# An mLSTM layer's keys, values and gate rows turned by VectorE, its decode memories made by ScalarE and VectorE, and a reordered opening

## The chip, the cores and the metric

The program runs on one core of a Trainium2 chip. The metric is the device time of one execution in microseconds (us). TensorE (PE, with its weight loads PEld) multiplies matrices into PSUM, VectorE (DVE), ScalarE (ACT) and GpSimd (POOL) work on SBUF and PSUM, and SyncE (SP) issues the large weight loads. Each engine runs its own list of instructions in order; they wait for each other by semaphores.

## The reference

A two-layer decoder takes one step for a prompt of 512 tokens and 8 decode samples (T = 520 columns, D = 1024 features). Layer 0 mixes tokens with an mLSTM of 4 heads (keys of 128, values of 256), layer 1 with window attention; each layer then has a gated ConvFFN and a per-layer embedding. Only layer 0's mixer is touched, and the first norm:

```python
proj = rmsnorm(x) @ w_in              # q, k, v, o and 8 gate columns
# prompt, in chunks: C_new = w_old * C + sum_s w_s * k_s v_s^T
s = (q @ k.T) * exp(d - m_t)          # decays from running sums and maxima of the gates
num = w_inter * (q @ C) + s @ v
h = num / maximum(abs(qn), exp(-m_t))
y = (sigmoid(o) * h) @ w_out
# each of the 8 samples has a matrix memory of its own, of which one step is taken:
C = w_old * C + w_new * k v^T;  n = w_old * n + w_new * k;  num = q @ C
```

## The kernel before, in words

Activations are feature major: a tile is 128 features by 520 tokens. A float32 product is made of three reduced ones: `xH` and `wH` are rounded by ACT (`high`, L736), `xL` and `wL` are what rounding left, by DVE (`low`, L1852). A chunk (L1176) is 128 output features: 8 steps `k` of 6 matmuls (two token halves by three products). DVE reads each finished chunk from PSUM and scales it by the norm (`scaled_read`, L1902). Raw weights come on SP's queue, one 512 KB load a chunk, through a ring of three slots.

**Stages.** `kv` has 12 chunks (4 of keys, 8 of values), `qo` 12 (4 of queries, 8 of output gates); then the mLSTM core (L1436 to L1462: `scores`, `outer`, `values`, `turn_numerators`), the `mout` projection, and the rest of both layers. The order on each engine is written out by hand: one loop over the chunks of a stage for PE, one for ACT (L871) and one for DVE (L2002, L2128), POOL's list from L623.

**Opening.** Six warming matmuls (L1289), then chunks 0 and 1 of `kv` side by side as x arrives (`first_tiles`, L1255). Then PE sums the squares for the norm in groups (L1301), makes gate products (`gate_parts`, L1241), adds the groups that DVE copied (L1310), and goes on with chunk 2, between whose first and second step the gate rows are gathered (L1317).

**In `qo`.** Chunks 0 to 3 hold transposes of the 12 key and value tiles on PE between their products (`turn_tile`, L1326: 5 a tile, into PSUM; DVE L2029 and ACT L850 copy the result), and chunk 1 the gate columns too (L1337). `mask`, `stack_keys` and `stack_values` on DVE split the samples' keys and values; after each of chunks 4 to 11 comes `sample_products` (L1362): four matmuls that make a sample's outer product in PSUM, and `memory_query` (L1353) of the sample before it. DVE's `new_memory` (L2064) adds outer product and old memory. POOL stores each memory, scales a head's keys, and loads the memory two samples on into the same of two buffers (L655 to L667).

## Time and profile before

| | us |
|---|---|
| median of 3 runs (1314.55 to 1314.82) | 1314.68 |
| the profiled execution, whole | 1314.32 |
| its span, first to last instruction | 1312.5 |
| PE busy in the span | 1304.9 |
| DVE busy | 856.1 |
| ACT busy | 583.2 |
| POOL busy | 68.0 |

The profile has the span, 1.8 us less than the execution's own time. A busy PE here means an instruction in flight; matmuls overlap, so that the time that one takes on the path is the distance from its start to the next start. TensorE's granted clock was 0.999 of full speed over the span.

### The profile page before, as it was taken

To read this page: it belongs to the slowest core of one execution; us is meant where nothing else is said; L and a number is where in the kernel's file an instruction comes from. 1 tells how busy PE (TensorE), PEld (TensorE's weight loads), DVE (VectorE), ACT (ScalarE), POOL (GpSimd) and SP (SyncE) were. 2 spreads that over 40 slices of the span, in tenths; PEclk is the share of its full clock that TensorE was granted. 3 is DMA by queue.
4 is the path that set the end of the run, shared out by engine and by line. 5 is a ranking of instruction groups with operands and counts; after the bars stand their busy time and mean duration, and the time that the engine had idled before them with its cause. 6 is when DMAs were issued, how large, how long until landed. Compare 5 with 4: busy or idle time off the path is not lost.

```text
span 1312.5 us, 25501 instructions
## 1 busy us (share of the span) xinstructions
PE 1304.9 (99%) x10940; PEld 1270.3 (97%) x10940; DVE 856.1 (65%) x1554; ACT 583.2 (44%) x1033; POOL 68.0 (5%) x104
## 2 busy tenths in 40 slices
PE   9999999999999999999999999999999999999998
PEld 8999989999999999999999987999999999999998
DVE  6437676887777775222887788698777777432385
ACT  5222354654444443222755768554444444322371
POOL 1110331000000000000012010000000000000000
PEclk9999999999999999999999999999999999999999
DMA  5543732223233234222414232221232233322231
GB/s 176 168 108 99 239 113 79 84 66 96 84 95 97 84 95 134 89 89 83 145 33 160 83 98 79 83 79 42 91 97 92 86 98 105 116 89 89 77 130 66
DMA packets 35089, 131.64 MB, mean 100 GB/s; under 512 B 4228, under 2 KB 4812, under 8 KB 34688
## 3 DMA queue, kind: packets, MB, share of 16 engines
q1 hardware_dynamic: 29520, 111.33, 26.5%
q0 software_dynamic: 5024, 18.05, 4.4%
q8 instruction: 86, 1.41, 0.4%
q10 hardware_dynamic: 432, 0.64, 0.2%
q14 instruction: 27, 0.22, 0.0%
HBM read 121.08 MB, written 10.05 MB: 100 GB/s over the span
## 4 chain that ended last, share of the span: by engine, by line
PE 96%; DVE 2%; ACT 2%; issue 0%; POOL 0%; DVEq 0%; ACTq 0%; POOLq 0%
PE tile L1159 24%; PE tile L1161 24%; PE tile L1163 24%; PE tile L1169 4%; PE tile L1170 4%; PE tile L1171 4%; PE tile L1674 1%; PE side L1169 1%; PE side L1170 1%; PE side L1171 1%; DVE wL L1857 0%; PE side L1289 0%; ACT xH L768 0%; PE side L1334 0%; ACT wH L741 0%
## 5 line engine op out<-in xcount | busy, mean ns | idle before, releaser
L741 ACT ACTIVATE wH<-raw 128x1024 fp32r<-128x1024 f32 (+1 forms) x190 | 210.7, 1112 | 381.1 <-DMA raw<-in_w_up 149.1
L1159 PE MATMUL tile<-xH,wH 128*128 128x260 f32 x1800 | 364.4, 283 | 0.0
L1163 PE MATMUL tile<-xH,wL 128*128 128x260 f32 x1800 | 362.7, 283 | 0.0
L1161 PE MATMUL tile<-xL,wH 128*128 128x260 f32 x1800 | 362.2, 283 | 0.0
L1857 DVE TENSOR_TENSOR wL<-raw,wH 128x1024 fp32r<-128x1024 f32 (+1 forms) x190 | 246.1, 1296 | 154.4 <-ACT wH L741 150.2
L1159 PEld LDWEIGHTS tile<-xH,wH 128*128 128x128 f32 x1800 | 277.3, 189 | 3.2 <-DVE kvq L1905 2.6
L1163 PEld LDWEIGHTS tile<-xH,wL 128*128 128x128 f32 x1800 | 277.5, 188 | 0.0
L1161 PEld LDWEIGHTS tile<-xL,wH 128*128 128x128 f32 x1800 | 276.8, 188 | 0.0
L1905 DVE SCALAR_TENSOR_TENSOR u<-tile,rstd 128x520 f32<-128x520 f32 x96 | 67.1, 699 | 122.8 <-PE tile L1163 122.7
L1159 PE MATMUL tile<-hidH,wH 128*128 128x260 f32 x616 | 124.3, 283 | 0.0
L1163 PE MATMUL tile<-hidH,wL 128*128 128x260 f32 x616 | 123.8, 282 | 0.0
L1161 PE MATMUL tile<-hidL,wH 128*128 128x260 f32 x616 | 123.8, 282 | 0.0
L1169 PE MATMUL tile<-xH,wH 128*128 128x260 f32 x400 | 116.0, 290 | 0.1
L1170 PE MATMUL tile<-xL,wH 128*128 128x260 f32 x400 | 113.1, 283 | 0.0
L1171 PE MATMUL tile<-xH,wL 128*128 128x260 f32 x400 | 112.8, 282 | 0.0
L1161 PEld LDWEIGHTS tile<-hidL,wH 128*128 128x128 f32 x616 | 95.1, 188 | 0.0
L1163 PEld LDWEIGHTS tile<-hidH,wL 128*128 128x128 f32 x616 | 94.9, 188 | 0.0
L1159 PEld LDWEIGHTS tile<-hidH,wH 128*128 128x128 f32 x616 | 94.8, 188 | 0.0
L1169 PEld LDWEIGHTS tile<-xH,wH 128*128 128x128 f32 x400 | 75.3, 188 | 2.8 <-issue 2.3
L1170 PEld LDWEIGHTS tile<-xL,wH 128*128 128x128 f32 x400 | 75.2, 188 | 0.3
L1171 PEld LDWEIGHTS tile<-xH,wL 128*128 128x128 f32 x400 | 75.3, 188 | 0.0
L959 ACT ACTIVATE cv<-u,taps 128x520 f32<-128x520 f32 x44 | 36.2, 822 | 47.7 <-DVE u L1905 47.2
(462 smaller groups left out, 1895.8 us busy)
## 6 DMA issues: line engine op xcount, KB each, us to landing
raw<-in_w_up SPq DMA_DIRECT2D x88, 512.0 KB, 3.6
raw<-in_w_down SPq DMA_DIRECT2D x32, 704.0 KB, 4.1
raw<-in_w_ple SPq DMA_DIRECT2D x16, 512.0 KB, 5.3
raw<-in_w_qo SPq DMA_DIRECT2D x12, 512.0 KB, 3.6
raw<-in_w_qkv SPq DMA_DIRECT2D x12, 512.0 KB, 3.6
raw<-in_w_kv SPq DMA_DIRECT2D x10, 512.0 KB, 3.6
cring<-in_c_in POOLq DMA_DIRECT2D x8, 512.0 KB, 4.5
out_c_s<-cring POOLq DMA_DIRECT2D x8, 512.0 KB, 3.6
```

Source lines behind the costliest of these rows:

```text
L741: nc.scalar.activation(wH[j][:, 0:n], raw[j][:, 0:n], ACT.Copy).then_inc(s_high, 1)
L959: nc.scalar.activation(dst[:], u[:, r, 2:], ACT.Identity, bias=taps[:, r, 3:4], scale=taps[:, r, 2:3]).then_inc(s_ca, 1)
L1159: nc.tensor.matmul(out[:, q, 0:HT], wh, x[0][:, k, tokens(q)], start=first, stop=False)
L1161: nc.tensor.matmul(out[:, q, 0:HT], wh, x[1][:, k, tokens(q)], start=False, stop=False)
L1163: mm = nc.tensor.matmul(out[:, q, 0:HT], wl, x[0][:, k, tokens(q)], start=False, stop=last)
L1169: nc.tensor.matmul(out, wh, x[0][:, k, tokens(q)], start=first, stop=False)
L1170: nc.tensor.matmul(out, wh, x[1][:, k, tokens(q)], start=False, stop=False)
L1171: return nc.tensor.matmul(out, wl, x[0][:, k, tokens(q)], start=False, stop=last)
L1674: nc.tensor.matmul(banks[half][:, e, at0 + 2 * HD - HD * m + k0:at0 + 3 * HD], queries[r, gp, m * P:m * P + P], qk[r, gp // 2, k0:HD * m + ...
L1857: nc.vector.tensor_tensor(wL[j][:, 0:n], raw[j][:, 0:n], wH[j][:, 0:n].bitcast(F32), ALU.subtract).then_inc(s_low, 1)
L1905: nc.vector.scalar_tensor_tensor(out=halves(dst), in0=bank(stage, c)[0:rows, :, 0:HT], scalar=scale, in1=halves(rstd[0:rows, :]), op0=ALU. ...
```

## The change

VectorE turns keys, values and gate rows itself, with 32 x 32 block transposes from SBUF to SBUF: `turn_blocks` takes 32 features of four tiles and 128 of the prompt's 512 tokens a call, 16 calls for each of three groups of four tiles, spread over the iterations of `kv` (5 to 11) and `qo` (0 to 6); `rows_to_columns` does the gate rows. PE's `turn_tile` and `gate_columns`, the copies after them and the split stacks are gone. The samples' rates go through a small DRAM tensor (`s_rows`) and are spread over the partitions by the load back; the samples' values are turned by one call (`vturn`), go through another (`v_rows`) into four partition groups, and `stream_shuffle` spreads one sample's values over all partitions (`spread_values`). ACT multiplies them by the keys (`outer_product`), DVE adds the old memory one chunk earlier than before, and PE keeps `memory_query` alone, after step `QUERIED` = 6 of a chunk. In the opening, DVE adds up the squares (`s_sqadd`), PE's grouped sum is gone, chunk 2 is begun earlier, and step 2 of chunk 0 is drawn forward. Its core:

```diff
+            nc.gpsimd.memset(cv[0:32, :], 0.0).then_inc(s_rows0, 1)
+            nc.gpsimd.memset(u[0:32, 1, :], 0.0).then_inc(s_rows0, 1)
+            nc.gpsimd.memset(vrows[:], 0.0).then_inc(s_zero, 1)
...
+            pool.wait_ge(s_rexp, 1)
+            pool.dma_start(g.s_rows, srow[:].rearrange("n a b -> n (a b)")).then_inc(s_rst, 16)
+            pool.wait_ge(s_rst, 16)
+            pool.dma_start(sbc[:].rearrange("p n a b -> p (n a b)"),
+                           g.s_rows.rearrange("n k -> (n k)").unsqueeze(0).to_broadcast([P, NH * 3 * DEC])
+                           ).then_inc(s_rates, 16)
+            pool.wait_ge(s_zero, 1)
+            pool.wait_ge(s_vturn, 1)
+            for a in range(4):
+                pool.dma_start(g.v_rows.rearrange("b (i a f) -> b i a f", a=4, f=32)[:, :, a, :],
+                               vturn[32 * a + 32 - DEC:32 * a + 32]).then_inc(s_vst, 16)
+            pool.wait_ge(s_vst, 16 * 4)
+            for a in range(4):
+                pool.dma_start(vrows[32 * a:32 * a + DEC, :], g.v_rows).then_inc(s_vrow, 16)
...
+                    pool.wait_ge(s_turned, 1)
...
-                if k in (1, 2):
-                    first_high(k - 1, 0)
+                if k in (1, 3):
+                    first_high(k // 2, 0)
...
+                if c == 4:
+                    act.wait_ge(s_rows, 1)
+                    nc.scalar.activation(srow[:], srow[:], ACT.Exp).then_inc(s_rexp, 1)
+                    nc.scalar.activation(erow, brow[:], ACT.Exp, scale=-1.0).then_inc(s_rexp, 1)
+                if c == 8:
+                    act.wait_ge(s_dml, 1)
+                    nc.scalar.activation(wcol[:], wcol[:], ACT.Exp).then_inc(s_wcol, 1)
+            def outer_product(b):
+                if b == 0:
+                    act.wait_ge(s_kw1, 1)
+                act.wait_ge(s_vbc, b + 1)
+                for n in range(NH):
+                    row = vbc[:, b % 2, n * DV:(n + 1) * DV]
+                    last = nc.scalar.activation(row, row, ACT.Copy, scale=ntmp[:, 0, n, b:b + 1])
+                last.then_inc(s_outer, 1)
...
             for c in range(COUNT["qo"]):
-                if c < NH:
-                    for i in range(3 * c, 3 * c + 3):
-                        if i % 2:
-                            turn_read(i)
                 high(*ahead("qo", c + 2))
-                if c == 4:
-                    act.wait_ge(s_dml, 1)
-                    nc.scalar.activation(wcol[:], wcol[:], ACT.Exp).then_inc(s_wcol, 1)
+                if 3 <= c < 3 + DEC:
+                    outer_product(c - 3)
...
+                pe.wait_ge(s_xh, 3)
+                first_product(0, 2, wH, xH)
+                first_product(0, 2, wL, xH)
+                pe.wait_ge(s_xr, 2)
+                first_product(0, 1, wH, xL)
                 pe.wait_ge(s_high0, 2)
                 for k in range(2):
                     first_product(1, k, wH, xH, start=k == 0)
-                pe.wait_ge(s_xr, 2)
-                first_product(0, 1, wH, xL)
+                pe.wait_ge(s_xr, 3)
+                first_product(0, 2, wH, xL)
...
-            for k in range(2, KT):
+            first_chunk(1, 2, 3)
+            for k in range(3, KT):
...
-            pe.wait_ge(s_const, 16)
-            pe.wait_ge(s_sq, KT)
-            for q in range(2):
-                for k in range(KT):
-                    j = k % 4
-                    mm = nc.tensor.matmul(sums[32 * j:32 * j + 32, q, 0:HT], ones[:, 0:32], squares[:, k, tokens(q)],
-                                          start=(k < 4), stop=(k >= 4), skip_group_check=True)
-            mm.then_inc(s_part, 1)
             pe.wait_ge(s_wg, 1)
             for k in range(KT):
                 mm = gate_parts(k)
             mm.then_inc(s_part, 1)
-            pe.wait_ge(s_partr, 1)
+            weights_ready(2)
+            first_chunk(2, 0, 2)
+            pe.wait_ge(s_const, 16)
+            pe.wait_ge(s_gpart, 1)
+            pe.wait_ge(s_sqadd, 1)
             for q in range(2):
-                mm = nc.tensor.matmul(sums[:, q, 0:HT], ones, acc[:, tokens(q)], start=True, stop=True)
+                mm = nc.tensor.matmul(sums[:, q, 0:HT], ones, squares[:, 0, tokens(q)], start=True, stop=True)
             mm.then_inc(s_squ, KT)
-            weights_ready(2)
-            pe.wait_ge(s_gpart, 1)
-            first_chunk(2, 0, 1)
+            first_chunk(2, 2, 5)
             pe.wait_ge(s_root, 1)
             for q in range(2):
                 mm = nc.tensor.matmul(sums[0:GROWS, q, 0:HT], gatein[:, GIN + q * GROWS:GIN + (q + 1) * GROWS], gpart[:],
                                       start=True, stop=True)
             mm.then_inc(s_gsum, 1)
-            first_chunk(2, 1, KT)
+            first_chunk(2, 5, KT)
...
+            def sample_norms():
+
+                pe.wait_ge(s_prod, 1)
+                nc.tensor.matmul(side[:, 0, 0:NH * DEC], ones, ntmp[:, 1].rearrange("p n b -> p (n b)"),
+                                 start=True, stop=True).then_inc(s_qns, 1)
 
             for c in range(COUNT["qo"]):
                 free_after("qo", c)
                 if c == 0:
                     pe.wait_ge(s_root, 1)
-                if c < NH:
-                    def turning(k):
-                        if c == 0 and k == 1:
-                            pe.wait_ge(s_read, READ0["qo"])
-                        if k in (1, 3, 5):
-                            turn_tile(3 * c + k // 2)
-                        if c == 1 and k % 2 == 0:
-                            gate_columns(k // 2)
-
-                    chunk("qo", c, X, between=turning)
-                else:
-                    chunk("qo", c, X)
-                    sample_products(c - NH)
+                def querying(k):
+                    if c >= NH and k == QUERIED:
+                        memory_query(c - NH)
+                    if c == 6 and k == QUERIED:
+                        sample_norms()
+
+                chunk("qo", c, X, between=querying)
...
...
+            dve.wait_ge(s_sq, KT)
+            chain.did(nc.vector.tensor_tensor(squares[:, 0:4, :], squares[:, 0:4, :], squares[:, 4:8, :], ALU.add))
             low("kv", 2)
-            dve.wait_ge(s_part, 1)
-            nc.vector.tensor_copy(halves(acc[:]), sums[:, :, 0:HT]).then_inc(s_partr, 1)
+            dve.wait_ge(s_dve, chain.n)
+            chain.link(nc.vector.tensor_tensor(squares[:, 0:2, :], squares[:, 0:2, :], squares[:, 2:4, :], ALU.add))
+            nc.vector.tensor_tensor(squares[:, 0, :], squares[:, 0, :], squares[:, 1, :], ALU.add).then_inc(s_sqadd, 1)
             low("kv", 3)
...
+            def turn_blocks(group, n0, n1):
+
+                for n in range(n0, n1):
+                    a, b = divmod(n, 4)
+                    rows, features = slice(32 * b, 32 * b + 32), slice(32 * a, 32 * a + 32)
+                    if group == 0:
+                        dst = ktok[rows, :, :, features].rearrange("p j n f -> p n j f")
+                        src = kvq[features, 0:NH, 0:SEQ].rearrange("p n (j b t) -> p b n j t", b=4, t=32)[:, b]
+                    else:
+                        i, m = 4 * group, 2 * (group - 1)
+                        dst = vtok[rows, :, m:m + 2, 0:2 * P].rearrange("p j n (h a f) -> p a n h j f", h=2, f=32)[:, a]
+                        src = kvq[features, i:i + 4, 0:SEQ].rearrange("p (n h) (j b t) -> p b n h j t", h=2, b=4, t=32)[:, b]
+                    last = nc.vector.transpose(dst, src)
+                if n1 == 16:
+                    last.then_inc(s_turned, 1)
+
+            def rows_to_columns(out, rows):
+
+                blocks = rows.rearrange("p (j b t) -> p j b t", b=4, t=32)
+                for b in range(4):
+                    last = nc.vector.transpose(out[32 * b:32 * b + 32], blocks[:, :, b, :])
+                last.then_inc(s_cols, 1)
...
+                    rows_to_columns(acol_wide, cv[0:32, 0:SEQ])
+                if c == 6:
+                    dve.wait_ge(s_rexp, 2)
+                    rows_to_columns(ecol_wide, u[0:32, 1, 0:SEQ])
+                if c == 5:
+                    turn_blocks(0, 0, 5)
+                if c == 6:
+                    turn_blocks(0, 5, 8)
+                if c == 7:
+                    column_shifts()
+                    turn_blocks(0, 8, 12)
+                if c == 8:
+                    turn_blocks(0, 12, 16)
+                    turn_blocks(1, 0, 1)
+                if c > 8:
+                    turn_blocks(1, 5 * (c - 9) + 1, 5 * (c - 9) + 6)
+            nc.vector.transpose(vturn[:], kvq[:, NH:3 * NH, T - 32:T]).then_inc(s_vturn, 1)
...
-                    mask(b + 1)
-                dve.wait_ge(s_outer, b + 1)
                 if b >= 2:
                     dve.wait_ge(s_snum, b - 1)
                 nc.vector.tensor_tensor(qmask[:, b % 2], kvq[:, 3 * NH:4 * NH, SEQ:T],
                                         eye[:, b * DEC:(b + 1) * DEC].unsqueeze(1).to_broadcast([P, NH, DEC]),
                                         ALU.mult)
+                dve.wait_ge(s_outer, b + 1)
                 dve.wait_ge(s_cin[b % 2], 16 * (b // 2 + 1))
                 for n in range(NH):
                     last = nc.vector.scalar_tensor_tensor(
                         out=cring[:, b % 2, n, :], in0=cring[:, b % 2, n, :], scalar=sbc[:, n, 0, b:b + 1],
-                        in1=side[:, n // 2, (n % 2) * DV:(n % 2 + 1) * DV], op0=ALU.mult, op1=ALU.add)
+                        in1=vbc[:, b % 2, n * DV:(n + 1) * DV], op0=ALU.mult, op1=ALU.add)
                 last.then_inc(s_cnew, 1)
...
+            def spread_values(b):
+                if b == 0:
+                    dve.wait_ge(s_vrow, 16 * 4)
+                if b >= 2:
+                    dve.wait_ge(s_cnew, b - 1)
+                nc.vector.stream_shuffle(vbc[:, b % 2, :], vrows[:], [b] * 32).then_inc(s_vbc, 1)
+
+            wold, wnew = sbc[:, :, 0, :], sbc[:, :, 1, :]
+
+            def sample_keys():
+                dve.wait_ge(s_rates, 16)
+                nc.vector.tensor_tensor(ntmp[:, 0], kvq[:, 0:NH, SEQ:T], wnew, ALU.mult).then_inc(s_kw1, 1)
+                dve.wait_ge(s_kw1, 1)
+                chain.link(nc.vector.tensor_tensor(nst[:], nst[:], wold, ALU.mult))
+                chain.link(nc.vector.tensor_tensor(nst[:], nst[:], ntmp[:, 0], ALU.add))
+
...
+            def sample_norms():
+                nc.vector.tensor_tensor(ntmp[:, 1], nst[:], kvq[:, 3 * NH:4 * NH, SEQ:T], ALU.mult).then_inc(s_prod, 1)
...
             for c in range(COUNT["qo"]):
-                if c < NH:
-                    for i in range(3 * c, 3 * c + 3):
-                        turn_read(i)
+                if c == COUNT["qo"] - 1:
+                    dve.wait_ge(s_snum, DEC)
+                    nc.vector.tensor_copy(stok[:], sums[0:STOK, 1, 0:DV]).then_inc(s_stok, 1)
                 scaled_read("qo", c, kvq[:, c + 3 * NH if c < NH else c, :], scale=DK_SCALE if c < NH else 1.0)
...
+                if 3 <= c < 3 + DEC:
+                    new_memory(c - 3)
+                if 2 <= c < 2 + DEC:
+                    spread_values(c - 2)
+                if c == 0:
+                    sample_keys()
+                    turn_blocks(2, 0, 3)
                 if c == 1:
-                    gate_columns()
-                    stack_keys()
-                if c in (2, 3):
-                    stack_values(c - 2)
+                    turn_blocks(2, 3, 8)
+                if c == 2:
+                    turn_blocks(2, 8, 11)
                 if c == 3:
-                    mask(0)
-                if c == 4:
-                    column_shifts()
+                    turn_blocks(2, 11, 12)
+                if c in (5, 6):
+                    turn_blocks(2, 2 * c + 2, 2 * c + 4)
+                if c == 3:
+                    sample_norms()
+                if c == 7:
+                    norm_inverses()
                 if c in (4, 7):
                     diag(c // 7)
-                if c >= NH:
-                    new_memory(c - NH)
```

## Rows read from the trace of the kernel before

**Rows 1.** The page, parts 1 and 4: busy time; the chain's shares.

```profile
PE 1304.9 (99%) x10940; PEld 1270.3 (97%) x10940; DVE 856.1 (65%) x1554; ACT 583.2 (44%) x1033; POOL 68.0 (5%) x104
...
PE 96%; DVE 2%; ACT 2%; issue 0%; POOL 0%; DVEq 0%; ACTq 0%; POOLq 0%
```

**Rows 2.** Windows: stretch, length, busy us of each engine, clock, DMA, GB/s.

```profile
48.00:82.60 34.60, 34.60 (x290) 34.60 (x290) 11.56 (x12) 7.50 (x7) 2.13 (x4) 1.00 0.39 122
...
122.20:170.40 48.20, 48.20 (x414) 44.80 (x414) 32.01 (x67) 16.36 (x25) 13.61 (x19) 1.00 0.66 218
```

**Rows 3.** Timeline of DVE in `kv`: start, us, what, [idle before].

```profile
53.79 0.70 DVE L1905 SCALAR_TENSOR_TENSOR kvq<-tile,rstd 128x520 f32<-128x520 f32 x1 [3.81 <-PE tile L1163]
54.53 1.23 DVE L1857 TENSOR_TENSOR wL<-raw,wH 128x1024 fp32r<-128x1024 f32 x1
59.56 0.70 DVE L1905 SCALAR_TENSOR_TENSOR kvq<-tile,rstd 128x520 f32<-128x520 f32 x1 [3.81 <-PE tile L1163]
```

**Rows 4.** Timeline of DVE: reads of `kv` 11, `qo` 5, 6, 11.

```profile
82.62 0.70 DVE L1905 SCALAR_TENSOR_TENSOR kvq<-tile,rstd 128x520 f32<-128x520 f32 x1 [3.81 <-PE tile L1163]
...
128.48 0.70 DVE L1905 SCALAR_TENSOR_TENSOR kvq<-tile,rstd 128x520 f32<-128x520 f32 x1 [0.76 <-PE tile L1163]
...
135.47 0.70 DVE L1905 SCALAR_TENSOR_TENSOR kvq<-tile,rstd 128x520 f32<-128x520 f32 x1 [2.30 <-PE tile L1163]
...
170.40 0.70 DVE L1905 SCALAR_TENSOR_TENSOR kvq<-tile,rstd 128x520 f32<-128x520 f32 x1 [2.70 <-PE tile L1163]
```

**Rows 5.** Timeline of PE: end of `qo`, a wait in the core.

```profile
170.20 0.63 PE L1369 MATMUL side<-vmask,kst 72*128 72x256 f32 x4
170.76 0.62 PE L1357 MATMUL sums<-cring,qmask 128*8 128x256 f32 x8
171.31 2.05 PE L1400 MATMUL tile<-kvq 128*128 128x128 f32 x16
...
181.45 1.10 PE L1412 MATMUL sums<-vtok,ktok 128*128 128x257 f32 x4 [0.40 <-ACT ytok L859]
```

**Rows 6.** Timeline of the opening, PE, with the squares on DVE.

```profile
6.58 0.75 PE L1252 MATMUL tile<-xH,wH 128*128 128x260 f32 x2
...
9.94 0.40 PE L1159 MATMUL tile<-xH,wH 128*128 128x260 f32 x2
...
14.24 1.91 DVE L1956 TENSOR_TENSOR kvq<-h 128x520 f32<-128x520 f32 x3
...
18.63 1.96 PE L1301 MATMUL sums<-kvq,const 128*32 128x260 f32 x32
...
20.41 1.94 PE L1245 MATMUL side<-h,wg 128*32 128x260 f32 x32
...
22.28 1.14 PE L1310 MATMUL sums<-acc,const 128*128 128x260 f32 x4
...
24.38 1.07 PE L1317 MATMUL sums<-gpart,front 128*36 128x260 f32 x4 [0.25 <-ACT rstd L824]
...
30.53 0.40 PE L1159 MATMUL sums<-xH,wH 128*128 128x260 f32 x2
```

**Rows 7.** Groups by form: count, busy us, mean ns, idle before.

```profile
L2075 DVE SCALAR_TENSOR_TENSOR cring<-cring,sbc,side 128x256 f32<-128x256 f32 x32 | 13.2, 470 | 0.0
L2061 DVE TENSOR_SCALAR vmask<-vst,const 72x1024 fp32r<-72x1024 f32 x8 | 6.0, 748 | 0.0
...
L2032 DVE COPY ktok<-side 128x512 f32<-128x512 f32 x2 | 1.4, 692 | 3.4 <-PE side L1334 3.3
...
L859 ACT ACTIVATE ytok<-tile,rden 128x256 f32<-128x256 f32 x8 | 3.3, 469 | 4.5 <-DVE rden L2113 4.5
```

**Rows 8.** POOL's stores (L657) and their landing; landing of loads (L667).

```profile
L657 POOL DMA_DIRECT2D out_c_s<-cring x8: 538/546/594, 128.0 to 173.2; - x8
...
DMA to landing us min/median/max: 2.9/3.6/5.8
...
DMA to landing us min/median/max: 3.9/4.4/4.6
```

More of the change, by code:

```diff
@@ L57 @@
 BOTH = 6
+QUERIED = 6
 MOUT_EXTRA = (1, 2, 0, 3, 4)
@@ L237, in build @@
         vtok = ml("vtok", [P, NB, NH, DV + 1])
-        ktoks = at("ktoks", [DEC, NH, P], ml.top)
-        vtoks = at("vtoks", [DEC, NH, DV], ml.top + size([P, NH, P]))
         prob_end = ml.top + size([P, 2, 1280])
@@ L819, in _ @@
             high("kv", 2)
-            act.wait_ge(s_part, 2)
-            nc.scalar.activation(gpart[:], side[:, 0, 0:HT], ACT.Copy).then_inc(s_gpart, 1)
+            act.wait_ge(s_part, 1)
+            nc.scalar.activation(gpart[:], sums[:, 0, 0:HT], ACT.Copy).then_inc(s_gpart, 1)
             high("kv", 3)
@@ L848, in decays @@
                 last.then_inc(s_expd, 1)
-            def turn_read(i):
-                act.wait_ge(s_turn, i + 1)
-                nc.scalar.activation(turned_to(i)[0], side[:, 1, :].rearrange("p (b c) -> p b c", b=NB),
-                                     ACT.Copy).then_inc(s_tra, 1)
             def numerators(n):
@@ L1244, in gate_parts @@
                     j = 2 * (k % 2) + q
-                    mm = nc.tensor.matmul(side[32 * j:32 * j + 32, 0, 0:HT], wg[:, k, :], h[:, k, tokens(q)],
+                    mm = nc.tensor.matmul(sums[32 * j:32 * j + 32, 0, 0:HT], wg[:, k, :], h[:, k, tokens(q)],
                                           start=(k < 2), stop=(k >= KT - 2), skip_group_check=True)
@@ L1323, in _ @@
                 chunk("kv", c, X)
-            def turn_tile(i):
-                if i >= 2:
-                    pe.wait_ge(s_trd if i % 2 == 0 else s_tra, i // 2)
-                if i >= 4 and i % 4 == 0:
-                    pe.wait_ge(s_tsr, i // 4)
-                nc.tensor.transpose(sums[0:DEC, 0, (i % 4) * P:(i % 4 + 1) * P], kvq[:, i, SEQ:T], ident)
-                for b in range(NB):
-                    mm = nc.tensor.transpose(side[:, i % 2, b * P:b * P + P], kvq[:, i, b * P:b * P + P], ident)
-                mm.then_inc(s_turn, 1)
-            def gate_columns(part):
-                if part == 0:
-                    pe.wait_ge(s_rexp, 2)
-                    pe.wait_ge(s_const_rest, 16)
-                b = part
-                nc.tensor.matmul(sums[:, 1, NH * b:NH * b + NH], cv[0:NH, b * P:b * P + P], ident[0:NH, 0:NH],
-                                 start=True, stop=True)
-                nc.tensor.matmul(sums[:, 1, 160 + NH * b:160 + NH * b + NH], erow[:, b * P:b * P + P],
-                                 ident[0:NH, 0:NH], start=True, stop=True)
-                mm = nc.tensor.matmul(sums[:, 1, 32 + 24 * b:56 + 24 * b], sel[:, b, :],
-                                      srow[:].rearrange("k a b -> k (a b)"), start=True, stop=True)
-                if part == NB - 1:
-                    mm = nc.tensor.matmul(sums[0:DEC, 1, 16:16 + NH], srow[:, 1, :], ident[0:NH, 0:NH], start=True, stop=True)
-                    mm.then_inc(s_cols, 1)
             def memory_query(b):
@@ L1360, in memory_query @@
                 mm.then_inc(s_snum, 1)
-            def sample_products(b):
-                if b == 0:
-                    pe.wait_ge(s_tra, 3 * NH // 2)
-                else:
-                    pe.wait_ge(s_cnew, b)
-                pe.wait_ge(s_vm, b + 1)
-                for n in range(NH):
-                    mm = nc.tensor.matmul(side[:, n // 2, (n % 2) * DV:(n % 2 + 1) * DV], kst[:, n, :],
-                                          vmask[:, b % 2, n, :], start=True, stop=True)
-                mm.then_inc(s_outer, 1)
-                if b:
-                    memory_query(b - 1)
+            def sample_norms():
+                pe.wait_ge(s_prod, 1)
+                nc.tensor.matmul(side[:, 0, 0:NH * DEC], ones, ntmp[:, 1].rearrange("p n b -> p (n b)"),
+                                 start=True, stop=True).then_inc(s_qns, 1)
             for c in range(COUNT["qo"]):
@@ L1439, in _ @@
             values(0, 0, 2)
-            memory_query(DEC - 1)
             scores(2)
@@ L1449, in _ @@
             mm.then_inc(s_st_t, 1)
-            pe.wait_ge(s_prod, 1)
-            nc.tensor.matmul(side[:, 0, 0:NH * DEC], ones, ntmp[:, 0].rearrange("p n b -> p (n b)"),
-                             start=True, stop=True).then_inc(s_qns, 1)
             outer(1, 2, NB)
@@ L2000, in shift_rows, with column_shifts @@
                 nc.vector.tensor_scalar(srow[:, 2, :], mout[:, 1:], -1.0, None, ALU.mult).then_inc(s_rows, 1)
+            def turn_blocks(group, n0, n1):
[17 more added lines that the diff above has]
+                last.then_inc(s_cols, 1)
+            def column_shifts():
+                dve.wait_ge(s_cols, 2)
+                dve.wait_ge(s_mspread, 16 * NH)
+                for n in range(NH):
+                    nc.vector.tensor_tensor(wcol[:, 0:NB, n], acol[:, :, n], ends(n), ALU.subtract)
+                    last = nc.vector.tensor_tensor(wcol[:, NB:, n], ends(n)[:, 0:NB - 1], ends(n)[:, 1:NB], ALU.subtract)
+                last.then_inc(s_dml, 1)
             for c in range(COUNT["kv"]):
```

118 lines of the change are left out of this document (32 added, 86 removed).

## The prediction

> **What bounds the kernel now.** I read the page first: PE is busy for 99% of the span, and the chain that ended last lies on PE for 96% of it [rows 1]. So an instruction taken off PE is time taken off, as long as what replaces it keeps up. The windows by stage say who has room [rows 2]: in the later `kv` chunks DVE works 11.6 us of 34.6, ACT 7.5; in `qo` 5 to 11 DVE works 32 of 48. A chunk of `kv` takes 59.56 - 53.79 = 5.77 us, of which DVE waits 3.81 for PE [rows 3]. That is 48 matmuls, so one costs 0.120 us on the path. Reads of finished chunks are the ruler for `qo` [rows 4]: from the read of `kv` 11 to that of `qo` 11 lie 170.40 - 82.62 = 87.78 us, though twelve plain chunks would take 12 x 5.77 = 69.2. The difference, 18.6 us, is what the change goes for: transposes, gate columns and sample products between the products. A last such pair stands behind chunk 11, 171.31 - 170.20 = 1.11 us [rows 5].
>
> **Part 1, the opening on PE.** From the first product to the end of steps 0 and 1 are 9.94 - 6.58 = 3.36 us [rows 6] for 24 matmuls, 2.88 at 0.120: 0.48 is lost to waits for rounded weights and x. The new order has step 2 of chunk 0 ready to fill them. Gain 0.45; bounds 0 and 0.48, and I take the upper side, because xH of step 2 no longer stands behind the second weight half on ACT. From the grouped squares to the first product of chunk 3 lie 30.53 - 18.63 = 11.90 us [rows 6]: squares 20.41 - 18.63 = 1.78, gate parts 22.28 - 20.41 = 1.87, eight steps of chunk 2 at 0.72 = 5.77, and 2.48 of sums, gate rows and waits for DVE and ACT. The first goes. Sum and gate rows are two pairs of fp32 matmuls; the second pair with its waits takes the place of some 0.75 us between steps, the first about 0.65. The new stretch is 1.87 + 5.77 + 1.40 = 9.04. Is DVE in time with its sum? Its squares end at 14.24 + 1.91 = 16.15 [rows 6]. An add of 2080 columns is estimated at 2.3 us by the line through 520 columns at 0.70 and 1024 at 1.23 [rows 3]; then `low` 1.23, an add of 1040 at 1.24, one of 520 at 0.70: about 21.7. PE comes to the wait at 18.6 - 0.45 + 1.87 + 1.44 = 21.5. I charge 0.25. **Opening: 0.45 + 11.90 - 9.04 - 0.25 = 3.1 us.**
>
> **Part 2, `qo` on PE.** Turning, gate columns and the four matmuls of each outer product go; eight `memory_query` stay. One costs between 171.31 - 170.76 = 0.55 [rows 5], behind other fp32 work, and 0.66: chunk 6 took 135.47 - 128.48 = 6.99 [rows 4], 1.22 over 5.77, less 0.56 for the outer product (170.76 - 170.20 [rows 5]). Alone between products it is the second: 8 x 0.66 = 5.3. The moved norms matmul: nothing to 0.66, I take 0.3. New `qo`: 69.2 + 5.3 + 0.3 = 74.8 against 87.78 + 1.11 = 88.9. **Gain 14.1 us.**
>
> **Part 3, the core.** The last `memory_query` leaves it: 0.55. The norms matmul that also leaves stands ahead of a wait of 0.40 for ACT's `ytok` [rows 5], which would only grow: I count nothing for it. Five small DVE steps leave too; they lay beside PE.
>
> **Part 4, what DVE takes on, and its cover.** The trace has no block transpose. Bounds for a call of 512 columns a partition: nothing excludes half of a two-source pass of 1024 elements at two a cycle, as L2061 has it (0.75 us, so 0.37), nor twice the PSUM copy of 512, 1.38. I take that copy, 0.69 [rows 7], as nearest: one source, 512 elements. An iteration of `kv` is then 0.73 read + 1.23 `low` + 5 x 0.69 = 5.4, below 5.77: free. The gate rows' eight calls of 128 columns (0.36 each by the line through 256 columns at 0.47 [rows 7] and 520 at 0.70) lie in iterations 4 and 6, which have room. Iteration 7 has eight column shifts (0.25 each by the same line's foot, 2.0) and four calls, 6.7, which is 0.9 over; the next three give it back at 0.4 each. The shuffle of 1024: 0.75 to 2.46 (L2061 once, `low` twice); I take `low`, 1.23. In `qo` from chunk 4 the period is 5.77 + 0.66 = 6.43. There DVE does read and `low` 1.96, mask 0.18, four additions at 0.41 = 1.65 (13.2 us for 32 [rows 7]; the operand moves from PSUM to SBUF, same size), shuffle 1.23: 5.0; with two calls in iterations 5 and 6, 6.4; iteration 7 with norms and `diag`, about 6.7, 0.3 over. All of it lags behind reads, not ahead of them, and `low` keeps its place behind the read.
>
> The new wait that counts is PE's for `new_memory(b)` inside chunk b + 4: PE stands in it 42 matmuls, 5.04 us, into the chunk; behind it are the rest of that chunk and everything else. DVE has the memory 1.96 + 0.18 + 1.65 = 3.8 us into the chunk. Slack 1.2, so nothing is charged. DVE in turn needs ACT's outer product: raw weights land up to 4.6 us into the chunk before, as POOL's loads of the same size do [rows 8], rounding takes at most `low`'s 1.23, four passes of 256 columns at 0.41 (L859, 3.3 us for eight [rows 7]) make 7.5, and DVE wants it at 6.43 + 2.1 = 8.5.
>
> **Part 5, POOL's list and the transfers.** Ten new DMAs (rates out and in, values four out and four in) stand ahead of `conv_old`, two `v_s` copies and all memory stores. An issue takes 0.55, a landing 2.9 to 5.8 for half a megabyte [rows 8]. The values are turned by about 85 in the new time (`kv` ends near 79.8; the last iteration takes 5.4 and the sample call of 256 columns 0.5); four issues, a landing taken at 2.9, four issues, a landing: 95. The first shuffle wants them after chunk 2, at 79.8 + 17.3 + 2 = 99. POOL is then free for the first store, at 106, after the three copies. Cost nothing; at 5.8 per landing 101, 2 us late on DVE, which the start of the memory chain, at 79.8 + 4 x 5.77 + 3.8, still covers in part. The buffer loop is tighter: a store (0.3 to start, up to 5.8 to land), a load (up to 4.6, 0.6 to issue) are 11.3 [rows 8], and from `new_memory(b)` to the additions of b + 2 there are 2 x 6.43 - 1.65 = 11.2, plus PE's slack of 1.2. At the medians, 3.6 and 4.4, it takes 8.9. No charge.
>
> **The sum.** 3.1 + 14.1 + 0.55 = 17.75. Taken from the profiled execution's own 1314.32 (span 1312.5 and 1.8 around it): 1296.6. The median of the runs shown is 0.36 above that execution, so 1296.9; I give 1297.2, with 0.3 for the small overruns of iterations 7.
>
> **Rivals.** First, **DVE becomes the bound**: transposes on a quarter of the partitions, between different partition groups, could cost 1.38 a call. The calls of `kv` 5 to 11 and `qo` 0 to 3 then come to about 1.96 + 5 x 1.38 = 8.9 a chunk against 5.77; worked through, DVE ends 20 us behind in `kv`, 10 more in `qo`, of which 1.2 is hidden: 28 lost, 1325. Slower starts at about 1.16 us a call. For it: no row shows the instruction. Against: the copy of 512 is 0.69, and a pass over 1024 takes 0.75 to 1.23. The Trainium skill ("VectorE: DVE Perf Modes", Rules for kernel authors) would leave a 128 x 128 transpose to TensorE where PSUM will do as its destination; by that rule the time would not fall. The trace bears it out little: the price on PE is on the path, and DVE waits 3.81 of 5.77 us. The same page's table has 311 ns for a 128 x 128 block transpose in bf16; an estimate from it and its 0.96 GHz clock, 311 + 384/0.96, is 0.71 us for 512 columns, and the sum would be the same.
>
> Second, **the memory buffers become the bound**: with the shorter period the stores and loads crowd (DMA share 0.66 already [rows 2]). If both take half as long again as their slowest, 11.3 becomes 16.5, 4 us over the 12.4 there are, for each of three turns of a buffer: 12 us back, 1309. Against it: the medians make 8.9 and leave 3.5, and the transfers only move nearer by 0.6 us in 7.
>
> Third, **the change does part of what it says**: the opening's gaps stay, because the sum of squares is late (adds at twice the line: 3.6 us more), 3.1 lost: 1300.
>
> **Numbers.** 82% for the forecast with its small losses (a call up to 0.9 us, which costs some 5: 1302.5; a query at 0.55: 0.9 less, and the core's wait for `ytok` shrinking by what DVE no longer does, 1 to 1.5: 1294.7), rival three among them; 7% for rival two between 1303 and 1310; 8% for rival one; 3% for no change by losses that add up. The range is 1294.7 to 1303. A measurement of this kernel tells 0.2%, 2.6 us, from no change: faster 0.89, same 0.03, slower 0.08.
>
> **What would show it.** Reads of `qo` 0 to 4 at 5.77 apart and of 5 to 11 at 6.4; no PE idle in `qo` waiting for DVE's `cring`; transposes of 512 at 0.6 to 0.75; chunk 3 of `kv` starting near 27.5 instead of 30.5. It is wrong if the transposes are over 0.9, if PE waits in `memory_query`, or if the reads of `kv` 5 to 11 drift apart beyond 5.8.

## The result and the profile after

The changed kernel took 1302.94 us in the median of five runs (1302.91 to 1304.31), the kernel before 1314.68 in the median of five (1314.34 to 1314.96): ratio 0.9915, 95% interval 0.9905 to 0.9926. The forecast was 1297.2 with a range of 1294.7 to 1303.0. So the sign was right, and of the 17.5 us that the forecast lies below the median of the kernel before, 11.7 came. The time is at the very end of the range: three of the five runs lie 0.1 us inside it, two 1.2 to 1.3 outside. The five runs lie in two groups, three at 1302.9 (mean granted clock 0.998 to 0.999) and two at 1304.2 to 1304.3 (0.997), and the profiled execution, 1304.2 us with a span of 1302.4, is of the second. So its trace explains an execution that took 1.3 us more than the median.

First the page, parts 1 and 4, against [rows 1]:

```profile
PE 1290.9 (99%) x10790; PEld 1257.8 (97%) x10790; DVE 888.9 (68%) x1597; ACT 593.4 (46%) x1059; POOL 73.7 (6%) x115
...
PE 94%; DVE 2%; ACT 2%; DMA 1%; issue 0%; ACTq 0%; DVEq 0%
```

PE does 14 us less, the span is 10.1 less. And the chain of waits has a new member, DMA with 1%, which had no share before. So a transfer is waited for somewhere, and the question is where.

Three marks on PE cut the span: the first product of `kv` 3, the first matmul of the scores, the first product of `mout`. Before they lie at 30.53 [rows 6], at 171.31 [rows 5] and here:

```profile
198.38 0.47 PE L1169 MATMUL tile<-xH,wH 128*128 128x260 f32 x1
```

After, in the timeline of PE, they lie here:

```profile
28.44 0.40 PE L1174 MATMUL sums<-xH,wH 128*128 128x260 f32 x2
...
161.82 1.95 PE L1375 MATMUL tile<-kvq 128*128 128x128 f32 x16
...
188.27 0.47 PE L1184 MATMUL tile<-xH,wH 128*128 128x260 f32 x1
```

From the start to the first mark 2.09 us are gained (forecast 3.1), from there to the scores 140.78 - 133.38 = 7.40 (forecast 14.1), in the core 27.07 - 26.45 = 0.62 (forecast 0.55); behind it nothing. The sum, 10.11, is the difference of the spans. So most of the missing time lies between `kv` 3 and the scores. Windows of `qo` show where (stretch, length, busy us of PE, PEld, DVE, ACT and POOL with their counts, granted clock, DMA share, GB/s):

```profile
98.00:106.00 8.00, 8.00 (x69) 8.00 (x68) 5.85 (x8) 0.00 (x0) 0.00 (x0) 1.00 1.06 226
...
108.00:110.00 2.00, 0.63 (x6) 0.42 (x4) 1.19 (x2) 2.00 (x5) 0.00 (x0) 1.00 0.07 29
110.00:112.00 2.00, 0.00 (x0) 0.00 (x0) 1.80 (x8) 1.25 (x2) 0.00 (x0) 0.76 0.00 0
112.00:114.00 2.00, 1.93 (x12) 1.09 (x13) 1.96 (x4) 0.73 (x2) 1.58 (x2) 0.50 0.29 119
114.00:116.00 2.00, 2.00 (x11) 2.00 (x10) 1.39 (x3) 0.97 (x3) 0.53 (x2) 0.50 0.63 174
116.00:118.00 2.00, 2.00 (x12) 2.00 (x11) 2.00 (x6) 0.00 (x0) 0.12 (x1) 0.53 0.80 297
118.00:120.00 2.00, 2.00 (x19) 2.00 (x19) 2.00 (x4) 1.33 (x2) 1.29 (x2) 1.00 0.61 242
```

Three things stand here one behind the other: the DMA engines are full for 8 us while ACT does nothing; then PE does nothing for over 3 us; then PE is busy again, but at a granted clock of 0.50, the 1.2 GHz level, and gets 11 or 12 matmuls done in 2 us instead of 19. PE's busy time hides the last: the three windows from 112 to 118 count as work. The chain of waits in that stretch (start, us, what) says what led to what:

```profile
97.83 9.80 DMA raw<-in_w_qo
107.67 0.94 issue
108.62 1.70 ACT vbc L859 x4
110.34 1.68 DVE cring L2048 x4
112.07 1.04 PE sums L1345 x8
...
113.84 0.43 PE tile L1176 x2
```

The raw weights of `qo` 5 take 9.80 us to land. What the chain calls issue, from 107.67 on, is ACT's `high` of these weights. ACT's order has `high` of those weights ahead of the outer product of sample 0, so that product starts at 108.62; DVE's order has `low` of the same weights ahead of the memory update; the memory is there at 112.0, and query 0 on PE has stood waiting. Behind it a pair of products takes 0.43 us, not 0.24. The queue of POOL says who filled the DMA engines; before:

```profile
82.89 3.45 POOL L648 DMA_DIRECT2D out_conv_old<-in_conv_prev  x1 [32.76 <-PE tile L1163]
90.28 0.52 POOL L652 DMA_DIRECT2D out_v_s<-in_vc_in  x1 [3.93 <-PE tile L1163]
101.68 0.51 POOL L652 DMA_DIRECT2D out_v_s<-in_vc_in  x1 [10.88 <-PE tile L1163]
```

and after:

```profile
87.28 2.28 POOL L653 DMA_DIRECT2D v_rows<-vturn  x4 [32.19 <-DVE vturn L2038]
91.06 2.05 POOL L657 DMA_DIRECT2D vrows<-v_rows  x4 [1.49 <-DMA v_rows<-vturn]
93.10 3.45 POOL L659 DMA_DIRECT2D out_conv_old<-in_conv_prev  x1
96.54 1.02 POOL L663 DMA_DIRECT2D out_v_s<-in_vc_in  x2
```

Before, each copy waited for a chunk of `qo` on PE, so the three were 7 and 11 us apart. After, they stand behind the value rows; when POOL comes to them, all three waits have been met, and they go out back to back, just ahead of the weights that SP issues at 97.83.

The trace of the kernel before held a sign of this. Its loads of `qo`'s weights that were issued between 78 and 112 us landed in

```profile
DMA to landing us min/median/max: 3.5/3.6/7.2
```

The 7.2 belongs to the load issued at 90.0, next to the first `v_s` copy and while `conv_old`, issued at 82.89 and 12.6 us on its way, was still under way. Nothing on PE waited for it there.

### The profile page after: what moved, and what is told of

Read it like the earlier page. It is cut to its first block, busy times and chain, and to the rows that moved or that the text cites. A ratio compares the mean times of both kernels' runs of the same rounds, so it can differ in the third digit from the quotient of the medians.

```text
span 1302.4 us, 25274 instructions
## 1 busy us (share of the span) xinstructions
PE 1290.9 (99%) x10790; PEld 1257.8 (97%) x10790; DVE 888.9 (68%) x1597; ACT 593.4 (46%) x1059; POOL 73.7 (6%) x115
## 4 chain that ended last, share of the span: by engine, by line
PE 94%; DVE 2%; ACT 2%; DMA 1%; issue 0%; ACTq 0%; DVEq 0%
PE tile L1174 24%; PE tile L1176 24%; PE tile L1178 24%; PE tile L1184 4%; PE tile L1185 4%; PE tile L1186 4%; PE tile L1646 1%; PE side L1184 1%; DMA raw<-in_w_qo 1%; PE side L1185 1%; PE side L1186 1%; ACT xH L780 0%; DMA raw<-in_w_kv 0%; PE sums L1345 0%; DVE wL L1829 0%
```

## The experiments

Theory: the copies, bunched behind the new DMAs, make one load of weights late; through the order of ACT and DVE that makes memory 0 late; PE stands 3.44 us and then runs at half clock, some 6 us lost in all. Rivals: the new narrow DMAs or the outer product on ACT are slow by themselves; or PE would wait for the late weights in any order; or the clock fell for something other than the wait. The first four share their runs of the kernel before (1314.25 us in the median), and so do the last four (1314.5).

**All three copies late.**

```diff
-            pool.wait_ge(s_mm, CHUNK0["qo"])
-            pool.dma_start(g.conv_old, g.conv_prev[:, :, :, 1, :]).then_inc(s_out, 16)
-            for i in range(2):
-                pool.wait_ge(s_mm, CHUNK0["qo"] + 1 + i)
-                r0, r1 = i * WINDOW // 2, (i + 1) * WINDOW // 2 - i
-                pool.dma_start(g.v_s[r0:r1], g.vc_in[r0 + 1:r1 + 1]).then_inc(s_out, 16)
...
             pool.dma_start(g.m_all, mout[:]).then_inc(s_out, 16)
             stored += 2
+            pool.wait_ge(s_mm, CHUNK0["qo"])
+            pool.dma_start(g.conv_old, g.conv_prev[:, :, :, 1, :]).then_inc(s_out, 16)
+            for i in range(2):
+                pool.wait_ge(s_mm, CHUNK0["qo"] + 1 + i)
+                r0, r1 = i * WINDOW // 2, (i + 1) * WINDOW // 2 - i
+                pool.dma_start(g.v_s[r0:r1], g.vc_in[r0 + 1:r1 + 1]).then_inc(s_out, 16)
```

> GpSimd's three cache copies (conv_old and the two v_s halves) are issued after the loop of the memories' stores instead of ahead of it; nothing else changes. Theory: back to back at 93 to 97 us they fill the DMA engines, the raw weights of `qo` 5 land 9.8 us after their issue, `high` of that chunk starts late, the outer product behind it too, and TensorE waits 3.44 us for memory 0 and then runs about 6 us at the lower clock. Without them: weights land in about 4 us, query 0 finds its memory, no wait over 1 us on TensorE in `qo`, granted clock 1.00 throughout, 1296.5 to 1298 us (6 under the changed kernel). Rival A: the ten narrow DMAs that go before (value rows) or ScalarE's outer products themselves make memory 0 late: wait and clock stay, 1302 to 1304. Rival B: the copies only take their share elsewhere: the wait goes, but 2 us or more come back where they now run, 1299 to 1301.

Measured: 1297.96 us (1297.93 to 1298.27), ratio 0.9875, interval 0.9861 to 0.989. Query 0 in the timeline of PE, and two windows:

```profile
108.01 0.40 PE L1178 MATMUL tile<-xH,wL 128*128 128x260 f32 x2
108.34 0.62 PE L1345 MATMUL sums<-cring,qmask 128*8 128x256 f32 x8
108.89 0.50 PE L1174 MATMUL tile<-xH,wH 128*128 128x260 f32 x2
109.23 0.40 PE L1176 MATMUL tile<-xL,wH 128*128 128x260 f32 x2
```

```profile
98.00:106.00 8.00, 8.00 (x69) 8.00 (x68) 7.50 (x12) 2.66 (x5) 0.00 (x0) 1.00 0.41 118
...
112.00:114.00 2.00, 2.00 (x19) 2.00 (x18) 2.00 (x6) 0.66 (x1) 0.15 (x1) 1.00 0.86 324
```

No wait, and the clock stays at 1.00. The slowest load of `qo`'s weights in this stretch lands in 4.0 us. The theory holds. Rival A falls, since the value rows and the outer products are all still there, and rival B, since nothing comes back where the copies now run: the time is below its 1299. The three marks in this run:

```profile
28.22 0.40 PE L1174 MATMUL sums<-xH,wH 128*128 128x260 f32 x2
...
155.53 0.72 PE L1375 MATMUL tile<-kvq 128*128 128x128 f32 x5
...
181.98 0.47 PE L1184 MATMUL tile<-xH,wH 128*128 128x260 f32 x1
```

By them this kernel gains 2.31 us in the opening, 13.47 up to the scores and 0.62 in the core, 16.40 in all, again the difference of the spans (1312.5 - 1296.1). By the medians the bunched copies cost 1302.94 - 1297.96 = 4.98 us.

**Only `conv_old` late, only `v_s` late.** Each moves its own lines of the diff above.

> Only the conv_old copy is moved behind the loop of the memories' stores; the two v_s copies stay ahead of it. If conv_old's small pieces are what crowds the DMA engines, the time is that of all three late, 1296.5 to 1298. If the bytes of the v_s copies do it, the wait for memory 0 stays at some 3 us and the time at 1302 to 1304. If it takes the three on top of one another, the wait shrinks to 0 to 1 us, the clock holds, and the time is 1297 to 1299.

> Only the two v_s copies are moved behind the loop of the memories' stores; conv_old stays where it is. The mirror of the run with conv_old alone moved: 1296.5 to 1298 if the v_s copies are the cause, 1302 to 1304 if conv_old alone is, 1297 to 1299 if only all three together are.

Measured: 1297.90 us with `conv_old` late (1297.85 to 1298.09; ratio 0.9875, 0.986 to 0.9889), 1299.64 with `v_s` late (1298.95 to 1299.81). With `conv_old` late no load of weights takes over 4.1 us. With `conv_old` in place and `v_s` late, the slowest takes 7.5, and query 0 in the timeline of PE and the window behind it show:

```profile
109.37 0.62 PE L1345 MATMUL sums<-cring,qmask 128*8 128x256 f32 x8 [1.14 <-DVE cring L2048]
```

```profile
110.00:112.00 2.00, 2.00 (x17) 2.00 (x18) 1.96 (x4) 1.40 (x4) 1.26 (x2) 1.00 0.67 256
```

So `conv_old` alone makes a wait of 1.14 us in the profiled execution, the `v_s` copies alone none, and the three together 3.44. By the medians, against all three late, `conv_old` in its place costs 1.7 us, the `v_s` copies nothing, all three 5.0. The run with `conv_old` late fits its first expectation, and its third as well; the run with `v_s` late fits none of its three. Read together: without `conv_old` there is no loss, and with it the `v_s` copies, which cost nothing by themselves, make most of it. A wait of 1.14 leaves the clock where it was; that execution is the fastest of its four, and no trace shows what the others (1299.53 to 1299.81) lost.

**Something to do for PE in the wait.** The copies stay bunched; ahead of query 0, and there alone, 28 products go to a place that nobody reads.

```diff
+                    if c == NH and k == QUERIED:
+                        for _ in range(28):
+                            nc.tensor.matmul(side[:, 1, 0:HT], wH[SLOT[CHUNK0["qo"] + c]][:, 0:P], xH[:, 0, tokens(0)],
+                                             start=True, stop=True)
                     if c >= NH and k == QUERIED:
                         memory_query(c - NH)
```

> The copies stay where the change has them; ahead of query 0 TensorE gets 28 matmuls whose result nobody reads, some 6.7 us of work at 0.24 us each or less, which fill its wait for memory 0. Theory: the wait itself is lost all the same (and the filler runs some 3 us past it), but the granted clock stays at 1.00 behind it, so about 2.6 us of half-speed matmuls come back: from 1300.5 (filler that just fits) to 1305 (filler 3 us too long, clock kept: 1303 + 3.3 - 2.6 is about 1303.7). The clock is read from the rows of the windows at 112 to 120 us. Rival: the clock falls for another reason than the idle time (the DMA load, say), it shows 0.5 behind the filler too, and the time is 1306 to 1307.

Measured: 1301.55 us (1301.29 to 1301.7). The timeline of PE there, and the window behind:

```profile
108.46 3.48 PE L1363 MATMUL side<-xH,wH 128*128 128x260 f32 x28
111.96 0.62 PE L1345 MATMUL sums<-cring,qmask 128*8 128x256 f32 x8
```

```profile
112.00:114.00 2.00, 2.00 (x20) 1.57 (x21) 1.96 (x3) 0.79 (x2) 1.64 (x2) 1.00 0.36 143
```

The 28 products took 3.5 us, not the 6.7 that I gave as an upper figure, and so fill the wait almost exactly: query 0 starts at 111.96, in the changed kernel at 112.07. All that differs in the program is what PE does in between, and the clock stays at 1.00. The span is 1302.4 - 1299.8 = 2.6 us shorter. That is the price of the clock in the profiled execution; by the medians it is 1302.94 - 1301.55 = 1.4. The 2.6 agrees with the timeline of the changed kernel, where PE needs 6.10 us from 112.07 to 118.17 for one query and twelve pairs that take 0.55 + 0.34 + 11 x 0.24 = 3.53 at the upper level: 2.57. The DMA engines are as full as before (a share of 1.03 from 98 to 106 us against 1.06), so the rival (the clock falls for another reason than the idle time, such as that load) falls.

**Memory ahead of weights.** The copies stay bunched; ACT takes the outer product ahead of `high`, DVE the memory ahead of `low`.

```diff
-                high(*ahead("qo", c + 2))
                 if 3 <= c < 3 + DEC:
                     outer_product(c - 3)
+                high(*ahead("qo", c + 2))
...
-                if c < COUNT["qo"] - 1:
-                    low(*ahead("qo", c + 2))
                 if 3 <= c < 3 + DEC:
                     new_memory(c - 3)
+                if c < COUNT["qo"] - 1:
+                    low(*ahead("qo", c + 2))
```

> The copies stay where the change has them, so the raw weights of `qo` 5 land late as before. ScalarE makes its outer product ahead of `high` instead of behind it, and VectorE updates the memory ahead of `low`. Theory: late weights cost time only because outer product and memory stand behind the rounding of those weights in the two engines' order. Memory 0 is then ready before TensorE asks for it, the wait of 3.44 us goes, the clock stays at 1.00; what is left is that `low` of chunk 5 ends near 110, about 0.3 us after TensorE could start that chunk: 1298.0 to 1298.8. Rival: TensorE waits for the late weights of chunk 5 themselves, about as long: 1301 to 1304.

Measured: 1298.32 us (1298.11 to 1298.6). The landing of `qo`'s weights between 78 and 125 us, and the one wait that PE has left in that stretch:

```profile
DMA to landing us min/median/max: 3.7/3.9/10.0
```

```profile
110.27 0.48 PE L1174 MATMUL tile<-xH,wH 128*128 128x260 f32 x2 [0.22 <-DVE wL L1829]
```

The weights are as late as ever, 10.0 us, and cost 0.22. What made them dear was that the memory stood behind their rounding in the order of ACT and DVE.

**`conv_old` early.** It goes out in `kv`, behind the load of the gate rates, where POOL waits some 30 us for the turned values; the `v_s` copies stay.

```diff
                            ).then_inc(s_rates, 16)
+            pool.dma_start(g.conv_old, g.conv_prev[:, :, :, 1, :]).then_inc(s_out, 16)
             pool.wait_ge(s_zero, 1)
...
-            pool.wait_ge(s_mm, CHUNK0["qo"])
-            pool.dma_start(g.conv_old, g.conv_prev[:, :, :, 1, :]).then_inc(s_out, 16)
```

> Only conv_old moves, the other way: it is issued in the `kv` stretch, right behind the load of the gate rates near 55 us, where GpSimd waits some 30 us for the turned values. Theory: there too it makes weights land late for some 12 us, but in `kv` nothing but the next chunk hangs on them and two chunks are in hand: 1297.5 to 1298.5, as with conv_old late, and the weights of `kv` issued in that time take 6 us or more to land. Rival: TensorE waits in `kv` for a late chunk: 1299 to 1303.

Measured: 1298.03 us (1297.96 to 1298.07). Its issue on POOL, the window behind it, and the landing of weights from 30 to 86 us:

```profile
56.04 3.45 POOL L650 DMA_DIRECT2D out_conv_old<-in_conv_prev  x1
```

```profile
60.00:68.00 8.00, 8.00 (x69) 8.00 (x69) 7.51 (x10) 1.17 (x2) 0.00 (x0) 1.00 0.92 112
```

```profile
DMA to landing us min/median/max: 3.2/3.6/6.1
```

The DMA engines are at 0.92 here as well; the slowest load takes 6.1 us (I had expected 6 or more for several), and PE waits for none. Here, as behind the stores, PE waits for nothing that shares the engines with the copy, and the two places cost the same.

**The slack of the query.** Copies late as in the first run, and the query two steps sooner.

```diff
-QUERIED = 6
+QUERIED = 4
```

> The three copies late, and query b stands 4 steps into its chunk instead of 6, 1.44 us sooner. The forecast gave 1.2 us of slack between memory and query; the trace with the copies late shows 1.26. If that is right TensorE waits some 0.2 us in each of eight queries: 1.4 to 2 us over the run with the copies late, 1299.3 to 1300, at a granted clock of 1.00. If the slack is really larger, no change, 1298; if later memories are later than the first, 0.5 us or more a query, 1302 or above.

Measured: 1299.58 us (1299.56 to 1299.86), 1.62 over the run with the copies late, 0.20 for each of eight queries. In the groups of PE from 30 to 175 us:

```profile
L1345 PE MATMUL sums<-cring,qmask 128*8 128x256 f32 x64 | 5.0, 381 | 1.1 <-DVE cring L2048 0.3
```

The profile puts 1.1 us of it down as idle time of PE, and names `cring` as what the weight loads of all eight queries waited for (0.32 to 0.46 us each). 1.44 us sooner costs 0.20 a query, so the slack at step 6 is 1.24; the forecast had 1.2. With the weights in time the slack is what the forecast said; the wait of the changed kernel came from the weights.

**The opening alone**, on the kernel before.

```diff
-                if k in (1, 2):
-                    first_high(k - 1, 0)
+                if k in (1, 3):
+                    first_high(k // 2, 0)
...
-                for k in range(KT):
-                    j = k % 4
-                    mm = nc.tensor.matmul(sums[32 * j:32 * j + 32, q, 0:HT], ones[:, 0:32], squares[:, k, tokens(q)],
-                                          start=(k < 4), stop=(k >= 4), skip_group_check=True)
...
+                mm = nc.tensor.matmul(sums[:, q, 0:HT], ones, squares[:, 0, tokens(q)], start=True, stop=True)
...
+            chain.did(nc.vector.tensor_tensor(squares[:, 0:4, :], squares[:, 0:4, :], squares[:, 4:8, :], ALU.add))
```

> The kernel before with the opening of the change alone: order of the first tiles, squares added on VectorE, gate parts and the two short pairs between steps of chunk 2. The forecast says 3.1 us less than before, 1311.2; the trace of the changed kernel has chunk 3 start 2.1 us sooner, so 1312.2. If the late part of the opening gives it back, 1314.

Measured: 1312.16 us (1312.03 to 1312.77), ratio 0.9982, interval 0.9973 to 0.9991: 2.34 less by the medians. `kv` 3 starts here:

```profile
28.32 0.40 PE L1159 MATMUL sums<-xH,wH 128*128 128x260 f32 x2
```

2.21 us sooner than before [rows 6]. The opening keeps what it gains, and in this run it gains 2.2, not 3.1.

The version to keep is the change with `conv_old` (or all three copies) late: 1297.9 us, below both kernels.

## Why the prediction was right and wrong

| part | forecast | copies late | as changed |
|---|---|---|---|
| opening, to `kv` 3 | 3.1 | 2.31 | 2.09 |
| `kv` 3 to the scores | 14.1 | 13.47 | 7.40 |
| core | 0.55 | 0.62 | 0.62 |
| sum | 17.75 | 16.40 | 10.11 |

The columns come from profiled executions. By the medians the changed kernel falls 5.7 us short of the forecast; the copies cost 5.0 of it.

**Part 5 is the step that failed.** It says of the ten new DMAs and of the three copies behind them: "POOL is then free for the first store, at 106, after the three copies. Cost nothing". It counted the copies as time of POOL's queue and looked for who waits for POOL; there it was right, POOL is free in time. It did not count them as load on the 16 DMA engines at another moment than before. The waits for chunks that had spaced them were in the code, and behind a queue that is late such waits space nothing. Part 4 then took the landing of the weights from an undisturbed row: "raw weights land up to 4.6 us into the chunk before" [rows 8]. That row was of POOL's loads; the loads of weights themselves, with their 7.2 in the kernel before, were not looked at. They landed in 9.8, and the "slack 1.2" was gone, with a wait of 3.44 over. The same part had the chain whole: weights, rounding, outer product, memory, query. It priced it with the wrong landing. In my own list of signs, "PE waits in `memory_query`" is what came. That the range reaches the median all the same is luck: its upper end was priced for slow transposes, "a call up to 0.9 us", and they took 0.70.

**What the stall cost on top** was not in any step: 2.6 us at the 1.2 GHz level behind it. In the profiled execution 3.44 + 2.57 make 6.0 of the 6.07 between the last two columns of `kv` 3 to the scores.

**Part 2, mis-sized by some 0.6.** I took a query at 0.66; it costs 0.74. In the timeline with the copies late, the pair ahead of it takes 0.33 (108.01 to 108.34) instead of 0.24, the query 0.55, the pair behind it 0.34: 0.09 and 0.10 over, at either border. I got 0.66 by taking the outer product's 0.56 from the 1.22 of outer product and query in a row [rows 4, 5]. In the timeline of the kernel before, the pair ahead of the two takes its usual 0.24 (128.04 to 128.28), and only the pair behind is longer, by 0.11: the border ahead of a lone query was not in that row. Eight times 0.08 is the 0.63 by which 13.47 falls short of 14.1. The norms, 0.3 in the forecast, took 0.25 in the timeline with the copies late (121.91 to 122.16).

**Part 1, mis-sized by 1.0.** The opening of the changed kernel on PE, against [rows 6]:

```profile
6.77 0.51 PE L1267 MATMUL tile<-xH,wH 128*128 128x260 f32 x2 [0.67 <-ACT wH L807]
...
11.40 0.40 PE L1174 MATMUL tile<-xH,wH 128*128 128x260 f32 x2
...
18.65 1.96 PE L1260 MATMUL sums<-h,wg 128*32 128x260 f32 x32
...
22.08 1.04 PE L1327 MATMUL sums<-kvq,const 128*128 128x260 f32 x4
22.77 0.59 PE L1174 MATMUL side<-xH,wH 128*128 128x260 f32 x2
23.20 0.40 PE L1176 MATMUL side<-xL,wH 128*128 128x260 f32 x2
...
25.19 1.07 PE L1332 MATMUL sums<-gpart,front 128*36 128x260 f32 x4
26.18 0.51 PE L1174 MATMUL side<-xH,wH 128*128 128x260 f32 x2
```

From the first product to the end of steps 0 to 2 are 11.40 - 6.77 = 4.63 us; before, three pairs of 0.24 for each of two chunks behind 9.94 give 11.37, so 4.79. The reordering gained 0.16 where I had 0.45 (with the copies late, the same opening took 4.52). In this execution the first product also comes 0.19 later than before, behind a wait for ACT's first rounded weights, and so nothing is gained by 18.65, where the kernel before stood at 18.63. What is left of the gaps there I did not follow up. Then the two short pairs: the sums take 22.77 - 22.08 = 0.69 and lengthen the next pair of products by 0.19, the gate rows take 0.99 and lengthen the pairs at their borders by 0.09 and 0.12; together 2.08 us, 0.68 over my 0.65 + 0.75. The squares were in time, as the step said: DVE's adds took 2.32, 1.24 and 0.70 us for 2.3, 1.24 and 0.70 forecast, and ended at 21.44, PE came at 22.08. So the 0.25 that I charged for a wait was not due. 0.29 + 0.19 + 0.68 - 0.25 make 0.91 of the difference. The start of `kv` 3 varies from execution to execution: in the eight profiles of the changed kernel and its variants it lies between 28.05 and 28.44, a gain of 2.1 to 2.5.

**What held.** DVE's prices, in its groups from 30 to 172 us:

```profile
L1990 DVE STREAM_TRANSPOSE vtok<-kvq 32x512 f32<-32x512 f32 x32 | 22.5, 704 | 0.6
...
L2058 DVE STREAM_SHUFFLE vbc<-vrows 128x1024 f32<-128x1024 f32 x8 | 10.8, 1355 | 0.0
```

0.70 for a transpose (forecast 0.69), 1.36 for a shuffle (1.23); four additions to a memory took 1.67 us in all (1.65). The lower bound for a transpose was misread: L2061 is no pass over two sources, it is a TENSOR_SCALAR with one [rows 7]; nothing came to hang on it. Reads in `kv` 5 to 11 stay 5.77 apart, with a wait of DVE for PE left in each, as here in chunks 10 and 11:

```profile
74.78 0.70 DVE L1877 SCALAR_TENSOR_TENSOR kvq<-tile,rstd 128x520 f32<-128x520 f32 x1 [0.20 <-PE tile L1178]
...
80.54 0.70 DVE L1877 SCALAR_TENSOR_TENSOR kvq<-tile,rstd 128x520 f32<-128x520 f32 x1 [0.20 <-PE tile L1178]
```

So **rival one** (DVE becomes the bound) falls. The Trainium skill's rule for a 128 x 128 transpose, quoted there ("VectorE: DVE Perf Modes", Rules for kernel authors), does not decide here: the run with the copies late is 16.3 us below the kernel before, 13.5 of them between `kv` 3 and the scores, with the transposes on VectorE. **Rival two** (the buffers) falls: POOL's stores land in 3.2 us at the median, its loads in 4.7, and no query but the first waits for its memory. **Rival three** falls in its cause, since the squares were in time, though most of the opening's gaps did stay. With the one cause removed the kernel takes 1297.96, 0.76 over the forecast. Part of that closeness is luck. The kernel before took 1314.25 in the same runs, so the gain is 16.3, and the forecast had 17.5. The opening and the queries make the difference; the 0.3 charged for iterations 7, which PE never waited for, and the 0.43 by which the kernel before was itself faster there hide some of it.

## What to carry to other kernels

When steps are put into a queue ahead of others, price the ones that are pushed back at their new time and on every resource that they use: a copy that costs its queue nothing can still be in the way of a load on the same DMA engines. Waits that spaced transfers do so only as long as the queue is on time. Take the price of a landing from the transfers that the chain hangs on, and from the worst of them. Put what a short chain needs ahead of work that waits for loads on each engine of that chain, and look at the granted clock behind a stall of TensorE: here 3.44 us of waiting cost 2.6 more.

## What the runs showed of the hardware beyond what was expected

- TensorE's clock, in the profiled executions: after 3.44 us of idle time it ran at the lower level (granted 0.50) until 118, some 6 us, 2.6 us lost; idle for 1.14 us, or busy with products that nobody reads, it stayed at the upper one.
- `conv_old` moves 352 KB in pieces of 32 bytes (8 floats a row of its access pattern) and took 11.8 to 12.6 us to land in all ten runs, wherever it stood; the `v_s` copy of 512 KB took 4.6 to 4.9 in the three runs where `conv_old` stood well apart and 9.8 to 10.3 in the five where it went out right behind it. The Trainium skill ("DMA: Bandwidth & Descriptors", Specifications) wants at least 512 bytes in a piece for full rate, and the runs are in line with it: 29 GB/s (352 KB in 12.3 us) against 109 (512 KB in 4.8). No run moved the same bytes in larger pieces, so that the pieces are the reason is not shown. What the copies add for others is in the landing of a 512 KB load of weights: 3.6 us at the median, up to 7.5 beside `conv_old`, 9.7 to 10.0 beside all three.
- A small group of fp32 matmuls between products costs its own time and 0.1 to 0.2 us at its borders: 0.74 for a query of 0.55.
